# Routing and norms of a two-layer network: sums by token, logits from the raw residual, the last output in four stores

### What does this kernel compute?

```python
# T = 256 tokens, D = 1024, 8 experts, 2 of them per token, all float32
mod = silu(c) @ ada_w[layer] + ada_b[layer]           # adaLN: shift, scale, gate for mixer and ffn
h = rmsnorm(x, norm_mix_g) * (1 + sc_m) + sh_m
x = x + g_m * mixer(h)                                 # layer 0: gated unit + S5; layer 1: latent attention
h = rmsnorm(x, norm_ffn_g) * (1 + sc_f) + sh_f
x = x + g_f * ffn(h)                                   # layer 0: dense SwiGLU; layer 1:
#   logits = h @ w_router; the two best experts and softmax gates of each token
#   y = sum over the two of gate * (silu(h @ w1[e]) * (h @ w3[e])) @ w2[e]
return rmsnorm(x, final_g)
```

### Which lines change?

- Norms 1 to 4 sum with the squares as the stationary operand and one column of ones (`token_sum`), which gives two columns of sums, one value a token. Root and reciprocal work on these two columns; two matmuls with the identity (`rstd_rows`) spread the result to all rows in PSUM.
- Routing uses the residual `x` without its norm: logits are x times (router x gain), times 1/rms of the token, plus a shift. Token-major copies come from `x` and are scaled at their eviction; gain and shift are put on after the gather.
- Turns and most logit matmuls stand between the matmuls of the last output projection. `ada(22)` and `ada(23)` both stand ahead of the position matmuls. The gather waits for the mask tile by tile.
- adaLN products 10 and 11 go from TensorE to VectorE's `weigh`; VectorE gives their slots back in `take_columns`.
- In the last norm ScalarE multiplies six tiles by the norm's weights, VectorE the other two together with 1/rms. The output leaves in four stores of two tiles each.

```diff
...
+        ON_VECTOR = (10, 11, 18, 19, 20, 21)
...
-            eng.wait_ge(stored, 16)
+            for i, k in enumerate((6, 0, 2, 4)):
+                eng.wait_ge(h_dve, KD // 2 * applied_norms(N_NORM) + i + 1)
...
+                if final:
+                    for k in range(2):
+                        gain_final(k)
...
+            def gain_final(k):
+                eng.activation(x_gained[:, k, :], x[:, k, :], ACT.Copy, scale=kp("g_fin")[:, k:k + 1]).then_inc(h_act, 1)
...
+                if n:
+                    eng.activation(tok_std, bank[SS_BANK[n]][:, 16:18], ACT.Sqrt, bias=kp("eps"), scale=1.0 / D).then_inc(var_ready, 1)
+                    return
...
                 if final:
+                    for k in range(2, 6):
+                        gain_final(k)
                     return
...
+                eng.wait_ge(rstd_ready, 4)
                 for i in range(4):
                     if i == 2:
-                        eng.wait_ge(gdiff_ready, 1)
-                        eng.activation(gates[:, 1, :], gates[:, 0, :], ACT.Exp).then_inc(gexp_ready, 1)
-                    eng.wait_ge(tok_mm, i + 1)
-                    cut = slice((i % 2) * 512, (i % 2) * 512 + 512)
-                    eng.activation(tok_hi[:, i // 2, cut], bank[i][:, :], ACT.Copy)
-                    eng.activation(h_tok[:, i // 2, cut], bank[i][:, :], ACT.Copy).then_inc(tok_act, 1)
+                        copy_row(22)
+                    eng.wait_ge(tok_mm, i // 2 + 1)
+                    cut = slice((i // 2) * 512, (i // 2) * 512 + 512)
+                    eng.activation(tok_hi[:, i % 2, cut], bank[TOKEN_BANKS[i]][:, :], ACT.Copy, scale=tok_rstd[:, i % 2:i % 2 + 1])
+                    eng.activation(h_tok[:, i % 2, cut], bank[TOKEN_BANKS[i]][:, :], ACT.Copy, scale=tok_rstd[:, i % 2:i % 2 + 1])\
+                        .then_inc(tok_act, 1)
...
+                eng.wait_ge(gdiff_ready, 1)
+                eng.activation(gates[:, 1, :], gates[:, 0, :], ACT.Exp).then_inc(gexp_ready, 1)
+                eng.wait_ge(mod_ready, 4)
...
                         eng.wait_ge(hg_mm, KD * (a > 0) + k + 1)
-                        eng.activation(hg[:, a:b, k, :], bank[k][:, 0:(b - a) * SUB].rearrange("p (a b) -> p a b", a=b - a), ACT.Copy)\
-                            .then_inc(hg_act, 1)
+                        eng.activation(hg[:, a:b, k, :], bank[k][:, 0:(b - a) * SUB].rearrange("p (a b) -> p a b", a=b - a), ACT.Identity,
+                                       bias=mod[:, 72 + k:73 + k], scale=gain[:, 3, k:k + 1]).then_inc(hg_act, 1)
...
             def norm(n, final=False):
                 eng.wait_ge(var_ready, n + 1)
-                eng.reciprocal(rstd[:, :], var[:, :]).then_inc(rstd_ready, 1)
                 if n == 0:
+                    eng.reciprocal(rstd[:, :], var[:, :]).then_inc(rstd_ready, 1)
                     return
-                norm_apply(n, final)
+                eng.reciprocal(tok_rstd, tok_std).then_inc(rstd_ready, 1)
+                eng.wait_ge(rows_of_rstd, n if n < 3 else n - 1)
+                if final:
+                    norm_final()
...
+            def rstd_of(n):
+                return rstd[:, :] if n == 0 else bank[SS_BANK[n]][:, T:2 * T]
...
+
+                for k in (7, 6):
+                    ins = eng.scalar_tensor_tensor(h[:, k, :], x[:, k, :], kp("g_fin")[:, k:k + 1], rstd_of(4), ALU.mult, ALU.mult)
+                ins.then_inc(h_dve, 1)
+                for c in range(3):
+                    eng.wait_ge(h_act, KD // 2 * 3 + 2 * c + 2)
+                    k = slice(2 * c, 2 * c + 2)
+                    eng.tensor_tensor(h[:, k, :], x_gained[:, k, :], rstd_of(4).unsqueeze(1).to_broadcast([P, 2, T]), ALU.mult)\
+                        .then_inc(h_dve, 1)
 
             def norm_apply(n, final=False):
...
             norm_v()
             take_columns(8)
+            weigh(10)
             take_columns(9)
             make_gain(1).then_inc(mod_ready, 1)
+            gating()
             take_columns(10)
-            gating()
-            take_columns(11)
+            weigh(11, 0, 6)
...
             eng.wait_ge(glu_ready, 2)
...
+            weigh(11, 6)
+            take_columns(11)
...
                         eng.tensor_copy(att[:, g, :], bank[4 + g % 2][:, 0:T]).then_inc(o_ready, 1)
                 residual(64, WO_BANKS, proj_ready, lambda m: KD + m + 1, 0, 6)
+                eng.wait_ge(col_ready, 22)
                 take_columns(20)
                 take_columns(21)
                 make_gain(3).then_inc(mod_ready, 1)
+                eng.wait_ge(pd_s, 16)
+                link(eng.tensor_tensor(router_shift, router, mod[:, 72:80].unsqueeze(2).to_broadcast([P, KD, E_N]), ALU.mult))
+                eng.tensor_reduce(shift_sum, router_shift.rearrange("p k e -> p e k"), AX.X, ALU.add).then_inc(router_ready, 1)
+                eng.wait_ge(mod_ready, 4)
+                eng.tensor_tensor(router_gain, router, gain[:, 3, :].unsqueeze(2).to_broadcast([P, KD, E_N]), ALU.mult)\
+                    .then_inc(router_ready, 1)
+                eng.wait_ge(shift_mm, 1)
+                link(eng.tensor_copy(shift_logit, bank[5][:, 0:E_N]))
                 residual(64, WO_BANKS, proj_ready, lambda m: KD + m + 1, 6, KD)
-                norm(3, upto == 3)
+                eng.wait_ge(var_ready, 4)
+                eng.reciprocal(tok_rstd, tok_std).then_inc(rstd_ready, 1)
             if upto == 4:
-                eng.wait_ge(pd_s, 16)
...
+                for i in range(TT):
+                    ins = eng.scalar_tensor_tensor(logit[:, i, :], bank[4][:, i * E_N:(i + 1) * E_N], tok_rstd[:, i:i + 1], shift_logit,
+                                                   ALU.mult, ALU.add)
+                link(ins)
...
-                for i, one in enumerate((one1, one2)):
-                    link(eng.tensor_tensor(mine, place, one, ALU.mult))
-                    link(eng.tensor_reduce(slots[:, i, :], mine, AX.X, ALU.add))
+                link(eng.tensor_tensor(mine, place.unsqueeze(1).to_broadcast([P, 2, TT, E_N]), both, ALU.mult))
+                link(eng.tensor_reduce(slots[:, 0:2, :], mine, AX.X, ALU.add))
...
                     for i in range(TT):
-                        ins = eng.tensor_scalar(pick[:, i, cut], slot_no[:, cut], slots[:, 0, i:i + 1], None, ALU.is_equal)
-                    link(ins)
-                    for i in range(TT):
-                        ins = eng.scalar_tensor_tensor(pick_r[:, i, cut], slot_no[:, cut], slots[:, 1, i:i + 1], pick[:, i, cut],
-                                                       ALU.is_equal, ALU.add)
-                    ins.then_inc(pick_ready, 1)
+                        link(eng.tensor_scalar(pick[:, i, cut], slot_no[:, cut], slots[:, 0, i:i + 1], None, ALU.is_equal))
+                        eng.scalar_tensor_tensor(pick_r[:, i, cut], slot_no[:, cut], slots[:, 1, i:i + 1], pick[:, i, cut],
+                                                 ALU.is_equal, ALU.add).then_inc(pick_ready, 1)
...
-                ins.then_inc(rows_ready, 1)
+                eng.tensor_tensor(slots[:, 3, :], slots[:, 2, :], gates[:, 1, :], ALU.mult).then_inc(rows_ready, 1)
...
+            def token_sum(n, start=0, end=KD):
+
+                for k in range(start, end):
+                    if k % 2 == 0 or k > 6:
+                        eng.wait_ge(sq_ready, KD * n + k + (2 if k < 6 else 1))
+                    for i in range(TT):
+                        ins = eng.matmul(bank[SS_BANK[n]][:, 16 + i:17 + i], sq_of(n)[:, k, i * P:(i + 1) * P], ones[:, 0:1],
+                                         start=k == 0 and i == 0, stop=k == KD - 1, skip_group_check=True)
+                if end == KD:
+                    ins.then_inc(ss_ready, 1)
+
+            def rstd_rows(n):
+
+                eng.wait_ge(rstd_ready, n + 1)
+                for i in range(TT):
+                    ins = eng.matmul(bank[SS_BANK[n]][:, T + i * P:T + (i + 1) * P], tok_rstd[:, i:i + 1].to_broadcast([P, P]), ident,
+                                     start=True, stop=True, skip_group_check=True)
+                ins.then_inc(rows_of_rstd, 1)
+
+            def token_turn(start, end):
+
+                for k in range(start, end):
+                    for i in range(TT):
+                        ins = eng.transpose(bank[TOKEN_BANKS[2 * (k // 4) + i]][:, (k % 4) * P:(k % 4 + 1) * P],
+                                            x[:, k, i * P:(i + 1) * P], ident)
+                if end % 4 == 0:
+                    ins.then_inc(tok_mm, 1)
...
+            def token_logits(start, end):
+
+                for k in range(start, end):
+                    for i in range(TT):
+                        ins = eng.matmul(bank[SS_BANK[3]][:, i * E_N:(i + 1) * E_N], x[:, k, i * P:(i + 1) * P], router_gain[:, k, :],
+                                         start=False, stop=k == KD - 1, skip_group_check=True)
+                if end == KD:
```

(153 more changed lines are left out.)

43 lines of the change are left out of this document (18 added, 25 removed).

### What does the profiler show before the change?

The page is one execution under the profiler, slowest core; times in us unless marked ns, Lnnn a source line. Parts: engine busy times, 40 slices in busy tenths (PEclk is TensorE's granted clock), DMA queues, the critical chain, the costliest instruction groups (busy, mean ns, idle before and its releaser), DMA issues.

```text
span 1435.1 us, 25303 instructions
## 1 busy us (share of the span) xinstructions
PE 1324.4 (92%) x9512; PEld 732.1 (51%) x9513; DVE 461.4 (32%) x873; ACT 314.4 (22%) x544; POOL 89.9 (6%) x117
## 2 busy tenths in 40 slices
PE   5989899999999997998999998998998998899895
PEld 4876789999988586432333322332332332233234
DVE  4996346555446526333120110110110111011016
ACT  4652235333221313310111010110110111011014
POOL 0151000000000001200000000000000000000000
PEclk8989899999999997999999999999999999999998
DMA  9544857443484408699999999999999999999980
GB/s 398 212 177 172 358 217 291 185 184 123 160 315 159 192 1 348 250 427 427 402 428 430 381 428 427 411 430 429 412 430 429 428 413 429 427 414 430 427 365 30
DMA packets 33117, 466.38 MB, mean 325 GB/s; under 512 B 3680, under 2 KB 3808, under 8 KB 4256
## 3 DMA queue, kind: packets, MB, share of 16 engines
q1 hardware_dynamic: 32832, 464.56, 78.0%
q0 software_dynamic: 224, 0.94, 0.2%
HBM read 464.44 MB, written 1.05 MB: 324 GB/s over the span
## 4 chain that ended last, share of the span: by engine, by line
PE 69%; DMA 19%; DVE 3%; issue 2%; ACT 1%; SPq 0%; POOL 0%; DVEq 0%; PEldq 0%; ACTq 0%
PE psum L1962 23%; DMA ring<-in_moe 18%; PE psum L2027 10%; PE psum L1695 9%; PE psum L1724 4%; PE psum L1976 3%; PE psum L1783 2%; PE psum L1757 1%; PE psum L1666 1%; PE psum L1457 1%; PE psum L2020 1%; DMA ring<-in_pre 1%; PE psum L2041 1%; PE psum L1937 1%; PE psum L1595 1%
## 5 line engine op out<-in xcount | busy, mean ns | idle before, releaser
L1962 PE MATMUL psum<-ring 128*64 128x512 f32 x2016 | 449.7, 595 | 32.8 <-DMA ring<-in_moe 28.0
L1962 PEld LDWEIGHTS psum<-ring 128*64 128x64 f32 x2016 | 138.9, 137 | 315.0 <-issue 314.8
L1371 DVE TENSOR_TENSOR arena<-arena,psum 128x256 f32<-128x256 f32 x77 | 32.4, 421 | 494.0 <-ACT arena L830 491.8
L830 ACT ACTIVATE arena<-psum 128x256 f32<-128x256 f32 x77 | 29.6, 384 | 535.6 <-PE psum L1962 424.0
L1377 DVE TENSOR_TENSOR arena<-arena,psum 128x512 f32 x77 | 53.0, 688 | 217.2 <-PE psum L2027 198.5
L1695 PE MATMUL psum<-sq_r,arena_r 128*128 128x256 f32 x352 | 99.2, 282 | 1.5 <-PE psum L1724 1.5
L1695 PE MATMUL psum<-sq_r,ring_r 128*128 128x256 f32 x352 | 98.6, 280 | 0.0
L1695 PE MATMUL psum<-h_r,arena_r 128*128 128x256 f32 x352 | 98.5, 280 | 0.0
L1126 DVE TENSOR_TENSOR ring_r<-ring,arena_r 128x1024 fp32r<-128x1024 f32 x66 | 77.1, 1221 | 56.3 <-ACT arena_r L734 56.3
L515 POOL COPY ring<-arena 128x512 f32 x77 | 46.2, 616 | 759.1 <-PE psum L1962 641.3
L2027 PE MATMUL psum<-ring,arena 128*64 128x512 f32 x336 | 80.5, 600 | 6.2 <-DMA ring<-in_moe 6.2
(11 more groups left out here) (344 smaller groups left out, 1466.7 us busy)
## 6 DMA issues: line engine op xcount, KB each, us to landing
ring<-in_moe SPq DMA_DIRECT2D x168, 2048.0 KB, 19.3
ring<-in_pre SPq DMA_DIRECT2D x48, 2048.0 KB, 12.6
ring<-in_pre SPq DMA_DIRECT2D x5, 1024.0 KB, 5.5
ring<-in_pre SPq DMA_DIRECT2D x1, 1536.0 KB, 13.0
arena<-in_pa SPq DMA_DIRECT2D x1, 1154.0 KB, 5.5
x<-in_x SPq DMA_DIRECT2D x1, 1024.0 KB, 7.5
out<-h SPq DMA_DIRECT2D x1, 1024.0 KB, 3.9
ring<-in_pre SPq DMA_DIRECT2D x1, 768.0 KB, 9.7
```

The source lines that it names most:

```text
L830: eng.activation(by_tile(act_e[:, s, :]), up_part(side, s, 0), ACT.Silu).then_inc(e_silu, 1)
L1371: eng.tensor_tensor(by_tile(act_e[:, s, :]), by_tile(act_e[:, s, :]), up_part(side, s, 1), ALU.mult)\
L1962: ins = eng.matmul(bank[UP_BANK[side][s]][64 * j:64 * j + 64, :], hg_now[:, side, s, 4 * h + k, :], w[:, k, j, :], start=h == 0 and k == 0 ...
```

### What were the times without the change?

| | |
|---|---|
| time, median of 3 runs | 1434.56 us (1431.76 to 1434.95) |
| profiled execution | 1436.93 us, span 1435.1 us |
| TensorE busy | 1324.4 us (92%) |
| VectorE busy | 461.4 us (32%) |
| ScalarE busy | 314.4 us (22%) |
| read from HBM | 464.44 MB, 324 GB/s over the span |
| 168 loads of expert weights | 2048.0 KB each, 19.3 us to landing |

### What was predicted before the run?

Weight loads bound the time from the first experts on; before that, TensorE and waits in turn. 1434.6 - 8.3 (routing) - 5.5 (end) + 0.8 (other norms) + 2 (first layer) = 1423.6 us, range 1418 to 1430.

### Faster or slower?

The edit hardly moved the run time (+0.41%).

The changed kernel takes 1440.2 us (1439.68 to 1442.6, 5 runs) against 1434.56 us before: ratio 1.0041, 95% interval 1.0024 to 1.0059. The forecast was 1423.6 us, faster. The profiled execution has a span of 1440.8 us against 1435.1, so the two traces differ by as much as the medians.

The account below looks back on a forecast made before the run.

Parts of the forecast that it names:

- the gains that should have paid for it: Routing -8.3 us and the end -5.5 us, with +0.8 us for the other norms.
- The late slots: First layer: dense layer's weights queue behind a slot VectorE gives back about 2 us later, +2 us.
- The forecast's way to a slower kernel: First layer: two slots freed by VectorE hold up the load queue some 15 us, 1438 us; slower given 0.05.
- The routing: Last projection to gather: logits at about 546.5 instead of 552.05, gather at about 556.6 instead of 564.87, -8.3 us.
- The end: Last norm and stores: smaller reciprocal, scale pairs halved on VectorE, last store 256 KB instead of 1,024 KB, -5.5 us.
- The other norms: Norms other than routing's and the last: gain nothing; sums by token and rows of rstd, +0.8 us for both.
- The load of expert weights: Before the experts: the ring of weight loads is refilled 5 us later, yet still before the experts start.

### Why was the prediction wrong?

The change made the kernel slower, 1440.2 us against 1434.56 (ratio 1.0041), where 1423.6 us was forecast. There are two causes. Two adaLN products moved from TensorE to VectorE give their ring slots back late, and this alone, put into the kernel before, costs 0.49% (1441.52 us). And the gains that should have paid for it, 13 us by the forecast, were used up by TensorE's clock, which fell in and behind matmuls of one and of eight columns. With the two products put back and the rest of the change left, the ratio was 1.0000; with the sums also widened to 128 columns 0.9950 (1427.5 us); with the logit matmuls widened too 0.9919 (1424.7 us), which is 11.6 of the 13 us. The last of these steps is clear in the trace and not by the times alone, whose ranges overlap.

**The late slots: right mechanism; the step that failed is that 2 us of lateness would be all.** The forecast saw that the dense layer's weights queue behind a slot that VectorE now gives back, and put 2 us on it. The queue did start again 2.1 us later (162.6 us instead of 160.5). A second slot, which the forecast passed over, is that of product 11: it comes back at 177.4 us instead of 164.4, since its columns wait behind half a weight item of the output projection, and from 178 to 184 us the queue moves 369 GB/s instead of 426. Together the weights were in 3.7 us later in the changed kernel's trace. In that of the kernel before with only the two products moved it was 1.4 us, or 3.2 when one allows for this trace running 1.8 us ahead already at 65 us, before anything that was edited.

What the forecast had at nothing is what the wait does to TensorE. Freed of two products, it came to norm 1 early and stood idle for 7.1 us; its granted clock went to 0.50. The sums took 3.6 us instead of 2.0, the projection behind them 9.8 instead of 6.9, and the stretch from there to the dense layer 12.3 instead of 11.2. So 2 us became 9.3: 3.7 of late weights and 5.6 behind them. With only the two products moved it was 9.2 us, counted in the same way: 3.2 of late weights, 3.0 in sums and projection at the low clock, and 3.0 behind them, 1.6 of which is a longer stand of TensorE whose reason the profile doesn't show. How much of the time the clock behind the wait costs by itself stays open: with 14 unread matmuls in the wait the sums and the projection ran at 1.00 and the dense layer started 4.4 us sooner after the sums, but the time stayed at 1439.9 us. The forecast's way to a slower kernel named this queue, with 15 us of hold-up and 1438 us; the queue was the right place, but the hold-up was 3.7 us, and that its time lies near the measured one is luck.

**The routing: the step that failed was the full clock.** The forecast priced all the small matmuls between the projection's parts at 0.11 us a record, read where the clock was 1.00, and kept the projection at 3.5 us a quarter. Work between the quarters of its second half took 9.9 us instead of 3.5, 6.4 more where 5 had been forecast. The larger miss is behind it: the two quarters that follow small matmuls took 5.4 us each, at a clock of 0.65 and 0.68, 3.8 us more than forecast together. So logits, forecast 5.5 us earlier, came 0.3 us earlier counted from the projection's second half (30.8 us after it, 31.1 before). From the logits to the gather it was 10.5 us, 10.1 by the forecast and 12.8 before. From the gather to the first expert it was 18.8 us instead of 17.6, at a clock of 0.82 instead of 0.89 over the gather; the forecast had nothing there, and the cause was not tried. From the start of the projection's second half to the first expert the change gained 1.4 us. With the products put back and sums and logits wide it gained 5.0 (56.5 us against 61.5), and 6.0 up to the gather.

**Also in the routing: VectorE's chain.** In the run with the products put back and sums and logits widened, GpSimd's four subtractions of 512 columns lie over the choice of experts, and four of VectorE's small operations beside them take 0.98 to 1.22 us instead of 0.18, such as the second line here:

```profile
549.44 4.96 POOL L531 TENSOR_TENSOR arena_r<-arena,arena_r 128x512 fp32r<-128x512 f32 x4 [136.70 <-ACT arena L841]
...
552.03 1.19 DVE L1322 TENSOR_TENSOR arena<-arena,keep 128x16 f32<-128x16 f32 x1
```

The chain from logits to the choice takes 6.5 us there, 4.6 in the kernel before, where only two subtractions lay beside it. The trace shows that they lie side by side; that one causes the other was not tried here. The Trainium skill, page "SBUF — State Buffer", section "SBUF: two separate sides", says that GpSimd and those VectorE instructions that read two inputs from SBUF take a shared port pair in turn, each for a whole instruction. These rows agree with it: the four slow operations have two inputs, and the reductions between them, with one input, took 0.17 us.

**The end: right in kind, 3.7 us instead of 5.5.** The reciprocal fell from 1.75 to 0.17 us and the stretch from its start to VectorE's last tile from 6.9 to 4.1 us. The small last store brought less than forecast: from the last tile to the end it is 3.5 us with 256 KB, 4.3 with 1,024 KB before. And the rows of 1/rms, which the forecast had left out here, took 1.23 us in the changed kernel, 0.72 with wide sums.

**The other norms: the direction was right, the size not.** Norm 2 was given a few tenths and cost 2.0 us: the matmuls of the rows and the two adaLN products behind its one-column sums took 6.0 us at 0.72. With the sums widened they take 4.3 us at 1.00.

**The load of expert weights** begins 21 us later, 10 us later counted from the projection's second half where 5 were forecast, and still costs nothing from the first expert on: from there to the return matmuls it is 824.7 us, 825.1 before. That it costs nothing held.

The Trainium skill, page "TensorE: Matmul & The Clock Gate", section "Part 1: The HAM clock gate", says that a gate sets the array's clock from how busy TensorE has lately been, and drops it in idle time. The idle wait agrees: with only the two products moved TensorE was busy for 0.66 of 7.2 us, and then ran at 0.50. Busy in the trace is another matter: 5.80 of 5.80 us were busy with one-column sums and turns, and the clock was 0.74. Here the measurement decides: it is not idle time alone that costs the clock, and with the sums widened to 128 columns the same stretch ran at 1.00.

### What carries over to other kernels?

Before matmuls of one or a few columns are put between large ones, read the granted clock behind such a run in the trace: their price at full clock is not what they cost the work behind them. Here a matmul against 128 columns took as long as one against a single column, within 3%, and gave back the clock. When a product moves to another engine, look for who gives its buffer back and when, and follow every load that queues behind it, whatever its own use. An engine freed early in front of a late load was no gain here: it waited, and its trace shows the work behind the wait at the low clock. And before two traces are compared by start times, look whether they agree ahead of the first edit; here two of them ran 1.8 us apart from the others.

### What did the runs show of the hardware?

- TensorE's granted clock fell with no idle time to be seen: 0.74 over 5.80 us of one-column sums and turns, and, with the sums widened, 0.56 over the 6.4 us behind 12 logit matmuls of 8 columns. The same work with sums and logits against 128 columns ran at 1.00.
- At 1.00, sums against 128 columns took 3% longer than sums against 1 column: the final sums are 3.84 us with wide sums, 3.73 in the changed kernel. When the clock fell within the one-column sums, they took 5.67 us with the two adaLN products back on TensorE and 6.31 with 14 unread matmuls in the early wait.
- Idle time did the same: after 7.1 us of waiting the next 3.6 us ran at 0.50.
